# Recurrence: a gate projection's product cut into two halves, set at four places between a token tile's own products

**Profile.** How to read it: one execution, slowest core, us unless ns; L and a number is a source line. 1 busy time by engine, 2 the same in 40 slices (tenths; PEclk the granted TensorE clock), 3 DMA queues, 4 the chain that set the end, 5 groups by cost and what they waited for, 6 DMA issues and landing times.

```text
span 1323.9 us, 19380 instructions
## 1 busy us (share of the span) xinstructions
PE 1274.8 (96%) x7790; PEld 1110.3 (84%) x7790; DVE 556.2 (42%) x1213; ACT 455.2 (34%) x1023; POOL 130.6 (10%) x222
## 2 busy tenths in 40 slices
PE   6999999999899999999999999999999999999997
PEld 5788889887578877798777887788999999999886
DVE  5663335656863225368733443222132222222511
ACT  5553224545753244356523332212122111212200
POOL 0000000011120000000110000000122212222100
PEclk9999999999999999999899999999999999999999
DMA  8432111110015410011213204331111131110432
GB/s 269 145 112 88 41 48 44 33 33 17 1 45 163 160 52 17 16 40 61 69 49 99 85 1 134 112 110 48 49 40 32 48 112 49 48 49 6 155 102 71
DMA packets 89929, 94.45 MB, mean 71 GB/s; under 512 B 8498, under 2 KB 64626, under 8 KB 89714
## 3 DMA queue, kind: packets, MB, share of 16 engines
q1 hardware_dynamic: 85506, 79.33, 19.7%
q0 software_dynamic: 4336, 13.90, 2.9%
HBM read 79.32 MB, written 13.89 MB: 70 GB/s over the span
## 4 chain that ended last, share of the span: by engine, by line
PE 88%; DVE 5%; ACT 3%; issue 2%; DMA 1%; SPq 0%; POOL 0%; POOLq 0%; ACTq 0%; DVEq 0%
PE heavy L883 14%; PE heavy L884 14%; PE heavy L885 14%; PE heavy L895 8%; PE heavy L897 8%; PE heavy L896 8%; PE heavy L960 4%; PE scores L1010 2%; PE attended L1035 2%; PE scores L1278 1%; PE scores L1177 1%; PE transposed L987 1%; PE transposed L1024 1%; PE heavy L905 1%; PE heavy L906 1%
## 5 line engine op out<-in xcount | busy, mean ns | idle before, releaser
L1443 ACT ACTIVATE arena<-heavy 128x364 f32<-128x364 f32 (+1 forms) x108 | 50.9, 471 | 374.2 <-PE heavy L885 369.1
L883 PE MATMUL heavy<-h_hi,rc_hi 128*128 128x364 f32 (+1 forms) x384 | 132.1, 344 | 0.0
L884 PE MATMUL heavy<-h_lo,rc_hi 128*128 128x364 f32 (+1 forms) x384 | 127.5, 332 | 0.0
L885 PE MATMUL heavy<-h_hi,rc_lo 128*128 128x364 f32 (+1 forms) x384 | 127.5, 332 | 0.0
L883 PE MATMUL heavy<-h_hi,rp_hi 128*128 128x364 f32 (+1 forms) x384 | 126.3, 329 | 0.0
L884 PE MATMUL heavy<-h_lo,rp_hi 128*128 128x364 f32 (+1 forms) x384 | 126.1, 328 | 0.0
L885 PE MATMUL heavy<-h_hi,rp_lo 128*128 128x364 f32 (+1 forms) x384 | 126.1, 328 | 0.0
L1910 DVE SCALAR_TENSOR_TENSOR arena<-arena,heavy 128x364 f32<-128x364 f32 (+1 forms) x48 | 25.5, 532 | 211.6 <-PE heavy L885 211.6
L660 POOL TENSOR_TENSOR merged<-merged,arena 128x364 f32<-128x364 f32 (+1 forms) x48 | 66.8, 1392 | 440.1 <-DVE arena L1910 440.1
L883 PEld LDWEIGHTS heavy<-h_hi,rc_hi 128*128 128x128 f32 x384 | 73.8, 192 | 4.3 <-issue 3.5
L884 PEld LDWEIGHTS heavy<-h_lo,rc_hi 128*128 128x128 f32 x384 | 73.7, 192 | 0.0
(11 more groups left out here) (346 smaller groups left out, 2841.5 us busy)
## 6 DMA issues: line engine op xcount, KB each, us to landing
out<-arena POOLq DMA_DIRECT2D x36, 256.0 KB, 3.3
rc_whole<-w_in SPq DMA_DIRECT2D x16, 512.0 KB, 3.9
rp_whole<-w_in SPq DMA_DIRECT2D x16, 512.0 KB, 4.0
arena<-x_prompt SPq DMA_DIRECT2D x8, 512.0 KB, 5.5
arena<-cache_k_a SPq DMA_DIRECT2D x16, 256.0 KB, 3.5
arena<-cache_v_a SPq DMA_DIRECT2D x16, 256.0 KB, 3.8
ra_whole<-w_in SPq DMA_DIRECT2D x8, 512.0 KB, 4.1
arena<-cache_mem_k SPq DMA_DIRECT2D x8, 512.0 KB, 4.8
```

The lines of the kernel that those rows point to most:

```text
L883: nc.tensor.matmul(out, a_hi, b_hi, start=(x == 0), stop=False)
L884: nc.tensor.matmul(out, a_hi, b_lo, start=False, stop=False)
L885: end = nc.tensor.matmul(out, a_lo, b_hi, start=False, stop=(x == len(terms) - 1))
L1443: nc.scalar.activation(tanh[m % 2][:, 0:cw], bank[:, 0:cw], ACT.Tanh, scale=0.5)\
```

**Starting point.**

- median of 3 runs: 1322.88 us (1320.0 to 1322.98)
- profiled execution, span: 1323.9 us
- PE busy: 1274.8 us (96%)
- DVE busy: 556.2 us (42%)
- ACT busy: 455.2 us (34%)
- chain that ended last, PE's share: 88%

**Task.**

```python
h = rmsnorm(x, norm_x)
proj = h @ w_in                       # mz: 512 of its columns, the gate path of branch M
...
def step(S, inp):                     # a chunk of 64 tokens, per head
    qc, kc, vc, lc = inp
    b = jnp.cumsum(lc, axis=2)
    diff = b[:, :, :, None, :] - b[:, :, None, :, :]
    dec = jnp.exp(jnp.where(tril[:, :, None], diff, -jnp.inf))
    att = jnp.einsum('bhtd,bhtsd,bhsd->bhts', qc, dec, kc)
    o = jnp.einsum('bhts,bhsv->bhtv', att, vc) + jnp.einsum('bhtd,bhdv->bhtv', qc * jnp.exp(b), S)
    b_last = b[:, :, -1, :]
    S = jnp.exp(b_last)[..., None] * S + jnp.einsum(
        'bhsd,bhsv->bhdv', kc * jnp.exp(b_last[:, :, None, :] - b), vc)
    return S, o
...
um = (om.reshape(B, T, M_WIDTH) * jax.nn.silu(mz)) @ w_branch[2]
```

**Modification.** The first job of tiles 1 to 6 is cut in two halves of 12 matmuls, one ahead of the second level as before, one behind it; the second job of a tile is cut likewise, one half ahead of `within`, one behind it. The sums of both halves stay in the job's own bank. The orders on ScalarE and VectorE, and the first job of tile 0, are as they were.

```diff
-            def split_product(out, terms):
-                for x, (a_hi, a_lo, b_hi, b_lo) in enumerate(terms):
+            def split_product(out, terms, first=0, last=None):
+                last = len(terms) if last is None else last
+                for x, (a_hi, a_lo, b_hi, b_lo) in list(enumerate(terms))[first:last]:
                     nc.tensor.matmul(out, a_hi, b_hi, start=(x == 0), stop=False)
                     nc.tensor.matmul(out, a_hi, b_lo, start=False, stop=False)
                     end = nc.tensor.matmul(out, a_lo, b_hi, start=False, stop=(x == len(terms) - 1))
                 return end
+
+            def half_of(n, x):
+
+                _, kind, f, c = JOBS[n]
+                t = slice(CH[c][0], CH[c][0] + CH[c][1])
+                if x == 0:
+                    hv_wait_free(pe, n - 2)
+                    pe.wait_ge(ring_split, LOAD_OF[kind, f] + 1)
+                w_hi, w_lo, _ = ring_of(LOAD_OF[kind, f])
+                end = split_product(HV[n % 2][:, 0:CH[c][1]],
+                                    [(w_hi[:, k, :], w_lo[:, k, :], h_hi[:, k, t], h_lo[:, k, t]) for k in range(KD)],
+                                    4 * x, 4 * x + 4)
+                if x == 1:
+                    end.then_inc(hv_full[n % 2], 1)
...
                 level(r, 3 * r)
                 decayed_transposed(r)
                 for n in fill_G(r, 0) if r else []:
-                    heavy(n)
+                    half_of(n, 0)
                 level(r, 3 * r + 1)
+                for n in fill_G(r, 0) if r else []:
+                    half_of(n, 1)
                 chunk_updates(r)
                 if r:
                     tail_transposed(TG + r - 1)
                 level(r, 3 * r + 2)
                 for n in fill_G(r, 1):
-                    heavy(n)
+                    half_of(n, 0)
                 within(r)
+                for n in fill_G(r, 1):
+                    half_of(n, 1)
                 pe.wait_ge(st_ready, 2 * r + 2)
                 pe.wait_ge(qe_ready, r + 1)
                 o = o_rows(TG + r)
```

**Estimate beforehand.** TensorE was taken to bound the recurrence, with next to nothing left to fill. 0 for the waits covered, plus 0.9 us at tile 7, plus some tenths for shorter matmul runs gave 1323.8 us, between 1320 and 1327.

**Outcome.** About level: a run takes 0.21% more time than it did.

| | before | after |
|---|---|---|
| median of 20 runs each | 1324.07 us (1320.0 to 1327.05) | 1327.36 us (1323.18 to 1329.3) |
| ratio, with its 95% interval | | 1.0021 (1.0013 to 1.0029) |
| profiled execution, span | 1323.9 us | 1326.9 us |

The change makes the kernel slower by 0.21%: 0.0021 x 1324 = 2.8 us, between 1.7 and 3.8. The 1322.88 us that the prediction started from were three of the runs of before; by the ratio they become 1325.7.

A forecast was written before the change was run, and what follows sets the result against it.

The forecast's parts named there:

- some tenths: In tiles with cut jobs: four short runs of matmuls where there were two, adding some tenths of a us.
- No wait to fill: TensorE's recurrence, 515 to 652 us: no wait the profile shows gets a half product, so 0 us for waits covered.
- 0.9 us at tile 7: Tile 6's second job ends 0.89 us later, behind the values' product, shifting the chain to tile 7's second level as much.
- The clock, as the way to the other side: Thin last tile: clock stays up, about 4 of 11.9 us come back, for 1319; faster by over 0.3% given 0.06.
- the drop at tile 7: Around the thin last tile: granted clock already 0.64, and a longer wait won't raise it.

**Why the prediction was right on the direction and small on the size.**

The forecast was a change within 0.3%, a little slower, by 0.9 us at the last tile and some tenths: 1323.8 us, between 1320 and 1327, from three runs at 1322.88. The kernel is slower by 0.21% (0.13 to 0.29), 2.8 us (1.7 to 3.8), which from 1322.88 is 1325.7. The direction and the range held, and the place and size of the larger term were right; the smaller term was set too low, and it turned out to be the larger one.

**Main cause.** The change makes the stretch from tile 1's first level to tile 7's second 2.08 us longer (77.68 us for 75.60, clock 1.00 in both). 1.20 us of it is busy time: in each of six tiles 0.2 us is lost at the two ends of the half product (weights that fill the array) that now stands between the second level and the state updates (weights on a part of it). 0.88 us is a longer wait at tile 7. With only the first jobs cut the stretch was 1.18 us longer, with only the second jobs 0.90, and with only the second jobs cut but tile 6's left whole 0.00. Over all executions, span times granted clock is 2.0 us more than before (1.4 to 2.6). The 0.8 us up to the 2.8 can be the clock of the executions, 0.991 on average with the change and 0.992 before, or noise; which of them, and whether the change has a part in that clock, isn't shown.

**No wait to fill: right.** The forecast read that TensorE's waits lie in tiles or places that get no half product. In the two profiles the waits for the third level's placing are 2.1 us before and 2.1 us after, and inside tiles 1 to 6 no other wait came up. Nothing was there to be gained, and nothing was.

**0.9 us at tile 7: right, and shown.** The second job of tile 6 now ends behind the values' product. ScalarE begins the high parts of w_mq when that job's tanh is done, VectorE's low parts follow, and only then the mask that tile 7's second level waits for. That wait went from 2.1 to 3.0 us. With the other second jobs cut and that one whole it was 2.1 again and the stretch 75.60 us, to the hundredth that of before.

**"Some tenths" for more and shorter runs of matmuls: the term that was mis-sized.** It measured 1.2 us, more than the term that got the attention. I had counted the runs of matmuls, four where there were two, as if any cut cost the same. It is the neighbours that decide. Around the values' product, whose weights fill the array, the cut cost nothing (a tile with two jobs took 13.15 us, as before); between the level and the updates it cost 0.2 us (13.35 us), with the half moved behind the updates 0.04, and with three stays a tile between and inside those two it was 14.09. The rows for this were in the trace of before: the first matmul of a product behind a level lasted 0.43 us, the others 0.33, and the load of the level's weights behind a product stood 0.23 us without a cause that the profile shows. I had seen that gap of about 0.2 us and not counted how many more of it the new order makes. The Trainium skill has a rule for it, on its page "TensorEngine Tiling (Array Packing)", under Key Properties: a change of the tiling mode, not of the tile alone, drains TensorE. The trace agrees for the way out of a full-array product: its last matmul holds a part-array product off for 0.26 us and a full-array one for 0.16 or 0.17. On the way in it shows no such difference, since the first step of a product is 0.25 us behind full-array products and 0.27 behind the level. Whether the step from the level (64 by 128) to the updates (64 by 64) costs something of its own no run shows: the level hands over after 0.64 us to the updates and to the half product alike.

**The clock, as the way to the other side: not what happened.** In the last tile the granted clock was 0.64 before and is 0.66 after, over 11.9 and 13.1 us. It does move the time of single executions: before the first cut the profile of the change was 2.0 us behind that of before, where the clock was 0.91 in one and 0.83 in the other from 400 to 420 us, and 1.35 us of it came back in tile 0, where it was 0.66 and 0.79. But the 2.08 us lie in a stretch at 1.00.

**What to carry to other kernels.**

Before filling the time between small products with a large one, look at what the engine does on both sides: where the neighbours use a part of the array, each stay of a full-array product cost time at both of its ends here, and the busy share hides it, since the engine counts as busy. Cut work only where a wait is read from the trace, and count the changes between full and part of the array in the new order, not the instructions: the two orders that left their number as it was cost 0.0 and 0.04 us a tile, the one that added two cost 0.2. And ask of the last piece moved what hangs on its end on the other engines: here a job that was no bottleneck itself gave the start to a chain that ended the stage.

**What the runs showed that I had not expected.**

- A run of part-array products pays for being broken: about 0.37 us for a piece of three full-array matmuls put into the middle of one (beyond their own 0.166 us each), against 0.2 us for a half product between two such runs. Half of the level takes 0.42 us to the next start where the whole took 0.64.
- Moving the state updates 2 us earlier, in order to save 0.2 us a tile, made the kernel 6.9 us slower. They came to wait, 4.8 us over six tiles, for VectorE's scaling of the previous tile, which reads the other half of the banks that they write. The profile names no cause for that wait ("issue"); the constant 0.79 to 0.80 us after the scaling's start does.
- With only the first jobs cut, the profiled execution kept its clock at 1.00 from 640 to 660 us, where the kernel before had 0.74, at the same 2.1 us wait for the mask. So the drop at tile 7, which the forecast took as given, doesn't come in every execution, and two profiles can differ there by more than the change.
